# Sums of squares of three RMS norms: GpSimd adds chunks 0 to 5, TensorE sums three tiles over partitions instead of eight

## The edit

In norms 1, 2 and 4 ScalarE writes the square of chunk 0 in float32 into a tile of its own, `total` (t1 for norm 2, the new acc for norms 1 and 4). GpSimd adds the squares of chunks 1 to 4 to it in place, and writes the sum with chunk 5 as bf16 into the ring buffer of chunk 5. TensorE sums that tile and the squares of chunks 6 and 7: three matmuls for each tile of a norm instead of eight. ScalarE squares chunks 0 to 3 of all tiles first, then chunks 4 to 7 tile by tile. GpSimd's additions stand among its weight transfers, in its one stream of instructions. Norms 0 and 3 stay as they are.

```diff
@@ -86,19 +86,30 @@
 
 
 SQ = [(0, tt, c) for tt in TILES for c in CHUNKS]
-SQ += [(2, tt, c) for c in CHUNKS for tt in range(2)] + [(2, tt, c) for tt in (2, 3) for c in CHUNKS]
-SQ += [(g, tt, c) for g in (1, 3, 4) for tt in TILES for c in CHUNKS]
-SQ_SLOT = {k: n % 4 for n, k in enumerate(k for k in SQ if k[0] != 3)}
-SQ_BEFORE = {k: m for m, k in zip([k for k in SQ if k[0] != 3], [k for k in SQ if k[0] != 3][4:])}
+SQ += [(2, tt, c) for c in CHUNKS for tt in range(2)]
+for _g, _tiles in ((2, (2, 3)), (1, TILES), (3, TILES), (4, TILES)):
+    _first = 0 if _g == 3 else 4
+    SQ += [(_g, tt, c) for c in range(_first) for tt in _tiles] + [(_g, tt, c) for tt in _tiles for c in range(_first, 8)]
+
+
+ADDED = [(g, tt, c) for g, tt, c in SQ if g in (1, 2, 4) and 0 < c < 6]
+SUMMED = [(g, tt, c) for g, tt, c in SQ if g in (0, 3) or c > 4]
+RING = [(g, tt, c) for g, tt, c in SQ if g == 0 or g != 3 and c > 0]
+SQ_SLOT = {k: n % 4 for n, k in enumerate(RING)}
+SQ_BEFORE = dict(zip(RING[4:], RING))
 for _tt in TILES:
     for _c in CHUNKS:
         SQ_SLOT[3, _tt, _c] = _c
         if _tt:
             SQ_BEFORE[3, _tt, _c] = (3, _tt - 1, _c)
+STAT_ORDER = [(0, tt, c) for tt in TILES for c in CHUNKS]
+STAT_ORDER += [(2, 0, 5), (2, 0, 6), (2, 1, 5), (2, 1, 6), (2, 0, 7), (2, 1, 7)]
+STAT_ORDER += [(g, tt, c) for g, tt, c in SUMMED if (g, tt) in ((2, 2), (2, 3)) or g == 1]
+STAT_ORDER += [k for k in SUMMED if k[0] == 3] + [k for k in SUMMED if k[0] == 4]
 NT = [(g, tt) for g in NORMS for tt in TILES]
 
 
-SUMS_BEHIND = {4: ((1, 6), (1, 7)), 5: ((0, 0), (0, 1)), 6: ((0, 2), (0, 3), (0, 4)), 7: ((0, 5),)}
+SUMS_BEHIND = {4: ((1, 6), (1, 7)), 5: (), 6: (), 7: ((0, 5),)}
 
 
 def tile_by_tile(tiles):
@@ -400,6 +411,7 @@
 
     late = cst_at + 4 * C_WS
     r2 = alloc("r2", [128, 2, 512], F32, at=late)
+    acc = alloc("acc", [128, 4, 512], F32, at=late)
     an = alloc("an", [128, 2, 2, 2, 128], BF16, at=late + 4096)
     mrow = alloc("mrow", [8, 1024], BF16, at=late + 6144)
     cm = alloc("cm", [128, 128], BF16, at=wsb_at)
@@ -454,7 +466,8 @@
 
     sq_act = sig("sq_act", [k for k in SQ if act_squares(*k)])
     sq_dve = sig("sq_dve", [k for k in SQ if not act_squares(*k)])
-    stat_mm = sig("stat_mm", SQ)
+    stat_mm = sig("stat_mm", STAT_ORDER)
+    sq_added = sig("sq_added", ADDED)
     rs_ln = sig("rs_ln", NT)
     rs_ok = sig("rs_ok", NT)
     y_dve = sig("y_dve", [(g, tt, c) for g, tt in NT for c in CHUNKS])
@@ -540,6 +553,10 @@
         else:
             e.wait_ge(dn_add.sem, dn_add.at[0 if g == 1 else 1, 1, c, tt])
 
+    def total(g, tt):
+
+        return t1[:, tt % 2, :] if g == 2 else acc[:, tt, :]
+
     def ts(tt):
         return slice(tt * 512, (tt + 1) * 512)
 
@@ -580,17 +597,20 @@
 
         bank = bank_of("stat", tt)[:, :] if g == 3 else pb[STAT[g][tt % 2]]
         for c in cs:
-            if c == 0 and g == 3:
+            first = c == (0 if g in (0, 3) else 5)
+            if first and g == 3:
                 pe_take(e, "stat", tt)
-            elif c == 0 and tt >= 2:
+            elif first and tt >= 2:
                 e.wait_ge(rs_ln.sem, rs_ln.at[g, tt - 2])
-            if act_squares(g, tt, c):
+            if (g, tt, c) in ADDED:
+                e.wait_ge(sq_added.sem, sq_added.at[g, tt, c])
+            elif act_squares(g, tt, c):
                 e.wait_ge(sq_act.sem, sq_act.at[g, tt, c])
             else:
                 e.wait_ge(sq_dve.sem, sq_dve.at[g, tt, c])
             if (g, tt, c) == (0, 0, 0):
                 e.wait_ge(setup.sem, setup.at["ones"])
-            e.matmul(bank, lhsT=ones[:, :], rhs=(sqb3 if g == 3 else sqb)[:, SQ_SLOT[g, tt, c], :], start=c == 0,
+            e.matmul(bank, lhsT=ones[:, :], rhs=(sqb3 if g == 3 else sqb)[:, SQ_SLOT[g, tt, c], :], start=first,
                      stop=c == 7).then_inc(stat_mm.sem, 1)
 
     def pe_wait_y(e, g, tt, c):
@@ -674,8 +694,8 @@
             for k in range(16):
                 mm = e.matmul(pb[m % 6], lhsT=wo[:, k, :], rhs=uT[:, k, ts(tt)], start=k == 0, stop=k == 15)
             mm.then_inc(wo_mm.sem, 1)
-            if half == 0 and dc >= 1:
-                pe_sums(e, 2, tt, (dc - 1,))
+            if half == 0 and dc == 7:
+                pe_sums(e, 2, tt, (5, 6))
             if half == 1 and dc >= 4:
                 for back, c in SUMS_BEHIND[dc]:
                     if tt >= back:
@@ -916,10 +936,20 @@
 
     def square_slot_free(e, g, tt, c):
         if (g, tt, c) in SQ_BEFORE:
-            e.wait_ge(stat_mm.sem, stat_mm.at[SQ_BEFORE[g, tt, c]])
+            before = SQ_BEFORE[g, tt, c]
+            if before in ADDED and before[2] < 5:
+                e.wait_ge(sq_added.sem, sq_added.at[before])
+            else:
+                e.wait_ge(stat_mm.sem, stat_mm.at[before])
 
     def act_square(e, g, tt, c):
         wait_h(e, g, tt, c)
+        if g in (1, 2, 4) and c == 0:
+
+            if g == 2 and tt >= 2:
+                e.wait_ge(sq_added.sem, sq_added.at[2, tt - 2, 5])
+            e.activation(out=total(g, tt), in_=hT[:, c, ts(tt)], func=AF.Square).then_inc(sq_act.sem, 1)
+            return
         square_slot_free(e, g, tt, c)
         e.activation(out=(sqb3 if g == 3 else sqb)[:, SQ_SLOT[g, tt, c], :], in_=hT[:, c, ts(tt)], func=AF.Square).then_inc(sq_act.sem, 1)
 
@@ -977,12 +1007,7 @@
                         act_sincos(e, "sin", s_sin)
                 act_sincos(e, "cos", s_cos)
             else:
-                for c in CHUNKS:
-                    act_square(e, 2, 2, c)
-                act_rsqrt(e, 2, 2)
-                for c in CHUNKS:
-                    act_square(e, 2, 3, c)
-                act_rsqrt(e, 2, 3)
+                act_squares_by_tile(e, 2, (2, 3))
 
     def act_sincos(e, w, dst):
         e.wait_ge(angle.sem, angle.at[w, 5])
@@ -1009,10 +1034,16 @@
                 if n > 0:
                     act_gate(e, l, G, n - 1)
             act_gate(e, l, G, 43)
-        for tt in TILES:
-            for c in CHUNKS:
-                act_square(e, 1 if l == 0 else 4, tt, c)
-            act_rsqrt(e, 1 if l == 0 else 4, tt)
+        act_squares_by_tile(e, 1 if l == 0 else 4, TILES)
+
+    def act_squares_by_tile(e, g, tiles):
+        for c in range(4):
+            for tt in tiles:
+                act_square(e, g, tt, c)
+        for tt in tiles:
+            for c in range(4, 8):
+                act_square(e, g, tt, c)
+            act_rsqrt(e, g, tt)
 
     def act_gate(e, l, G, n):
         i = (44 * G + n) % R
@@ -1282,6 +1313,7 @@
         k, cols = ROPE[h, u], ts(UNITS[u][1])
         e.wait_ge(unit_mm.sem, unit_mm.at[h, u])
         if k == 0:
+            e.wait_ge(sq_added.sem, sq_added.at[1, 3, 5])
             e.wait_ge(cos_in.sem, cos_in.last)
             e.wait_ge(sin_in.sem, sin_in.last)
         if k >= 2:
@@ -1419,6 +1451,22 @@
                 o, ne = offs[name % (4 + i)]
                 e.dma_start(out=slots[i][:, 0:ne], in_=wts_d[:, o:o + ne]).then_inc(wx_landed[i].sem, 16)
 
+        def add_square(g, tt, c):
+
+            e.wait_ge(sq_act.sem, sq_act.at[g, tt, c])
+            if (g, tt, c) != ADDED[0]:
+                e.wait_ge(sq_added.sem, sq_added.at[g, tt, c] - 1)
+            square = sqb[:, SQ_SLOT[g, tt, c], :]
+            e.tensor_tensor(out=square if c == 5 else total(g, tt), in0=total(g, tt), in1=square, op=ALU.add).then_inc(sq_added.sem, 1)
+
+        def add_squares(g, tiles, cs):
+            for c in cs if cs[0] == 1 else ():
+                for tt in tiles:
+                    add_square(g, tt, c)
+            for tt in tiles if cs[0] == 4 else ():
+                for c in cs:
+                    add_square(g, tt, c)
+
         e.iota(io_f[:, :], pattern=[[1, 256]], base=0, channel_multiplier=-1, allow_small_or_imprecise_dtypes=True).then_inc(iota_done.sem, 1)
         e.iota(s_pcol[:, 0:1], pattern=[[0, 1]], base=0, channel_multiplier=1, allow_small_or_imprecise_dtypes=True).then_inc(iota_done.sem, 1)
         e.wait_ge(x_in[0, 0].sem, x_in[0, 0].last)
@@ -1428,14 +1476,23 @@
         load_through(("Wo0", 0))
         e.wait_ge(s_mm.sem, s_mm.at[0, 15, 1])
         e.iota(s_kf[:, :], pattern=[[1, SEQ]], base=0, channel_multiplier=0, allow_small_or_imprecise_dtypes=True).then_inc(iota_done.sem, 1)
+        for c in CHUNKS:
+            load_through(("Wo%d" % c, 0))
+            if 0 < c < 6:
+                for tt in range(2):
+                    add_square(2, tt, c)
         load_through(("Wo0", 1))
         e.wait_ge(s_mm.sem, s_mm.at[1, 15, 1])
         load_rest("Wo%d", "Wo", wxo, 4)
+        add_squares(2, (2, 3), (1, 2, 3))
         load_through(("Wup0_0", 0))
+        add_squares(2, (2, 3), (4, 5))
         load_through(("Wd0_1_0", 0))
         e.wait_ge(tap.sem, tap.at[0, 1, 43, "u0"])
         load_rest("Wd0_1_%d", 0, wxd, 4)
+        add_squares(1, TILES, (1, 2, 3))
         load_through(("Wqk0", 0))
+        add_squares(1, TILES, (4, 5))
         e.wait_ge(dn_mm.sem, dn_mm.at[0, 1, 7, 3])
```

(2 more changed lines are left out.)

## The program it belongs to

```python
D_MODEL = 1024; BATCH = 8; SEQ = 2048; DEPTH = 2; D_FF = 2816
def rms_norm(x, g):
    y = x * lax.rsqrt(jnp.mean(x * x, axis=-1, keepdims=True) + EPS)
    return y * g
...
def reference(x, ...):
    h = x
    for i in range(DEPTH):
        y = rms_norm(h, mix_norm[i])
        h = h + (gmlp_mixer(y, ...) if i == 0 else moba_mixer(y, ...))
        h = h + conv_ffn(rms_norm(h, ffn_norm[i]), ...)
    return rms_norm(h, final_norm)
```

## The kernel as it stood

| what | value |
|---|---|
| median of 3 runs (lowest, highest) | 1811.65 us (1798.05, 1983.77) |
| the profiled execution: its time, its span | 1790.57 us, 1789.0 us |
| cores of the profiled execution | 1779.2 to 1789.0 us |
| TensorE busy | 1677.0 us, 94% |
| VectorE busy | 1272.3 us, 71% |
| ScalarE busy | 996.5 us, 56% |
| GpSimd busy | 178.5 us, 10% |
| chain of work that ended last | TensorE 81%, VectorE 8%, issue 5%, DMA 3%, ScalarE 2% |

### Profiler output for the unedited kernel

One profiled execution on the slowest core, in us unless ns is written; L12 is line 12 of the kernel. 1 busy time (PEld: TensorE's weight loads), 2 busy tenths in 40 slices (PEclk: granted clock), 3 DMA queues, 4 the chain that ended last, 5 costly groups with the idle time before them and its releaser, 6 DMA issues.

```text
span 1789.0 us, 30030 instructions; the slowest of 8 cores (1779.2 to 1789.0 us)
## 1 busy us (share of the span) xinstructions
PE 1677.0 (94%) x9455; PEld 831.8 (46%) x9632; DVE 1272.3 (71%) x2048; ACT 996.5 (56%) x1719; POOL 178.5 (10%) x233
## 2 busy tenths in 40 slices
PE   5999999999999999999888889888799999999996
PEld 1454445444444444444456564655344444444442
DVE  4366426539995299954887876887689982699836
ACT  3742384238882088833355651666569960588713
POOL 0011101100000000010222220221000000000000
PEclk8999999999999999999999999999899999999998
DMA  8545544722222222151112223222022222222305
GB/s 216 106 61 89 98 84 65 122 39 36 36 33 37 46 46 36 29 114 18 19 42 47 55 51 69 52 58 58 1 48 36 33 33 37 47 47 33 50 9 188
DMA packets 45545, 103.99 MB, mean 58 GB/s; under 512 B 3728, under 2 KB 16016, under 8 KB 44752
## 3 DMA queue, kind: packets, MB, share of 16 engines
q0 software_dynamic: 23040, 68.17, 24.0%
q1 hardware_dynamic: 22352, 33.90, 6.0%
HBM read 159.59 MB, written 10.62 MB: 95 GB/s over the span
## 4 chain that ended last, share of the span: by engine, by line
PE 81%; DVE 8%; issue 5%; DMA 3%; ACT 2%; DVEq 0%; POOL 0%; ACTq 0%; SPq 0%; POOLq 0%
PE pb L713 17%; PE pair L713 17%; PE pair L733 10%; PE pb L733 7%; PE pair L640 6%; PE pair L675 4%; PE pair L626 4%; PE pb L789 3%; PE pb L830 2%; DMA mrep2d<-maskrows 2%; PE pb L626 2%; PE pb L890 2%; PE pb L593 2%; DVE r L1291 2%; PE pb L675 2%
## 5 line engine op out<-in xcount | busy, mean ns | idle before, releaser
L713 PE MATMUL pb<-yT,wslot 128*128 128x512 bf16 x1380 | 310.0, 380 | 2.5 <-DVE yT L1178 0.9
L713 PE MATMUL pair<-yT,wslot 128*128 128x512 bf16 x1380 | 309.8, 380 | 1.5
L1246 DVE SCALAR_TENSOR_TENSOR tu<-au,cst,tu 128x512 f32<-128x512 f32 x352 | 266.4, 757 | 16.4 <-ACT tu L1008 4.2
L1246 DVE SCALAR_TENSOR_TENSOR tg<-ag,cst,tg 128x512 f32<-128x512 f32 x352 | 265.9, 755 | 5.3 <-ACT tg L1008 4.9
L1053 ACT ACTIVATE pT<-pair 128x1024 bf16<-128x1024 f32 (+1 forms) x160 | 150.0, 939 | 149.9 <-PE pair L866 147.0
L713 PEld LDWEIGHTS pb<-yT,wslot 128*128 128x128 bf16 x1408 | 137.5, 98 | 168.0 <-issue 2.4
L713 PEld LDWEIGHTS pair<-yT,wslot 128*128 128x128 bf16 x1408 | 137.6, 98 | 166.2
L1413 POOL DMA_DIRECT2D wslot<-wts x148 | 83.3, 563 | 1215.4 <-PE pb L713 621.8
L924 ACT ACTIVATE sqb<-hT 128x512 bf16<-128x512 f32 x132 | 77.5, 622 | 212.8 <-DVE hT L1254 86.6
L1003 ACT ACTIVATE ag<-pair 128x512 f32<-128x512 f32 x88 | 52.5, 597 | 149.8 <-PE pair L713 149.3
L733 PE MATMUL pair<-actT,wslot 128*128 128x512 bf16 x603 | 134.4, 380 | 0.7
(11 more groups left out here) (137 smaller groups left out, 2388.3 us busy)
## 6 DMA issues: line engine op xcount, KB each, us to landing
wslot<-wts POOLq DMA_DIRECT2D x84, 512.0 KB, 6.2
wslot<-wts POOLq DMA_DIRECT2D x40, 256.0 KB, 4.1
wslot<-wts POOLq DMA_DIRECT2D x24, 352.0 KB, 4.9
hT<-xT SPq DMA_DIRECT2D x8, 1024.0 KB, 9.5
mrep<-maskrows SPq DMA_DIRECT2D x16, 384.0 KB, 9.0
outT<-hT SPq DMA_DIRECT2D x3, 2048.0 KB, 7.0
mrep<-maskrows SPq DMA_DIRECT2D x8, 512.0 KB, 8.5
wxd<-wts POOLq DMA_DIRECT2D x8, 352.0 KB, 8.2
```

What stands on the lines that cost most here:

```text
L713: mm = e.matmul(pb[bank], lhsT=wu[:, k, b, :], rhs=yT[:, k, ts(tt)], start=k == 0, stop=k == 7)
L1246: e.scalar_tensor_tensor(out=t[:, i, :], in0=a[:, lo:lo + 512], scalar=cw(l, chunk, k), in1=t[:, i, :], op0=ALU.mult, op1=ALU.add).then_in ...
```

## Measured

Run time went down by 0.73%.

The changed kernel takes 0.9927 of the time of the kernel before, 95% interval 0.9904 to 0.995: about 13 us less. Of the executions compared, the median is 1780.8 us (10 executions) against 1795.9 us (17), 15.1 us less. The median of all 21 executions of each, 1804.0 us after and 1796.57 us before, says something else, because 11 of those of the changed kernel and 4 of those of the kernel before were disturbed and are left out of every comparison here. The profiled execution took 1777.02 us; before, 1790.57 us.

A forecast was written before the change was run, and what follows sets the result against it. TensorE was taken as the limit where the change acts. Removed matmuls, 13 us, and a removed wait, 5 us, gave 18 us off runs between 1790 and 1812 us: 1783 us, eight times in ten between 1764 and 1803 us.

The forecast's parts named there:

- The matmuls, 60 x 0.216 = 13 us: Norms 1, 2 and 4: five of eight sums removed in each of 12 tiles, saving 13 us of TensorE.
- The wait for squares, 5 us: Sums of chunks 0 and 1 stand behind ACT's squares; removing that wait saves 2.2 us per norm, 5 us for all.
- GpSimd hides its additions: 60 additions of about 1.38 us hide in four passes over all tiles; chunk 5 decides, with no new TensorE wait.
- The path to chunk 5's sum: Residual addition, square, GpSimd and hand-overs take some 3.3 us behind chunk 5's matmuls; TensorE needs the result 4.75 us later.
- The additions' length: Each of GpSimd's 60 additions was put at about 1.38 us, as long as its rope additions.
- The forecast's way to end slower: In-place additions several times longer than the rope's: TensorE waits some 3 us per tile, weights come late, ending near 1825 us.
- no transfer issued behind the additions: Weight transfers issued behind GpSimd's additions were said to still have some four groups per tile to land.
- the tail behind the last output matmul: The tail behind the kernel's last matmul was said to stay; no size given.
- All of the 18 us on the path: The whole sum of removed matmuls and removed wait, 18 us, was said to come off the kernel's time.

## Looking back

### Why the prediction was right

The forecast was 18 us off, to 1783 us, between 1764 and 1803 us, with no change beyond 2% by far the likeliest. Measured were 0.9927 of the time before (0.9904 to 0.995), 1780.8 us in the median of the executions compared, against 1795.9 us before. That it came within 2 us of 1783 is in part luck: the forecast started from the middle of 1790 to 1812 us, 5 us too high, and took off 18 us where 13 to 15 us were gained, and the two errors go against each other. The main cause is that TensorE was the limit in the output projections ahead of norms 2, 1 and 4, and that its stream there lost 60 matmuls and a wait. These four stretches became 17.9 us shorter together (2.16, 2.68, 6.49 and 6.54 us).

**The matmuls, 60 x 0.216 = 13 us.** Right. With five sums per tile put back on TensorE and all else left changed, the four stretches grew by 11.8 us. The last tile's five, which came behind the last output matmul there and hid in the tail, stood ahead of it in the kernel before, and are another 1.1 us: 12.9 us.

**The wait for squares, 5 us.** Right. In the kernel before, the sums of chunks 0 and 1 stood in TensorE's stream ahead of the squares that ScalarE could have ready, and cost 1.6 us in the second tile of an MLP's norm and 0.3 us in the later ones. With those sums moved one group later, and nothing given to GpSimd, the three stretches that had the wait became 5.2 us shorter, 5.0 us of it the wait. So 5 of the 18 us are not owed to GpSimd at all: the order of the old sums gives them.

**GpSimd hides its additions.** Right. With the additions cut to a single column the four stretches stayed the same to the hundredth of a us. The path to chunk 5's sum was forecast at 3.3 us behind its matmuls and measured at 3.3 us in the last two tiles of an MLP's norm, 2.9 to 4.0 us over all; in an MLP's norm TensorE comes for it 0.55 us after it is ready in the second tile and 1.1 to 1.7 us after in the others. The additions' length was taken from the rotary additions, 1.38 us; the 60 take 1.27 us on average, 1.15 us where nothing disturbs them. But the room is small: with each addition made twice the kernel became slower than the one before by 0.9%, since the sums waited for GpSimd by up to 4.8 us, and since the weight transfers that stand behind the additions in GpSimd's stream came 5.5 us late. The forecast's way to end slower, additions several times as long and weights that come late, is a real one: twice as much work in the same stream sufficed to lose the whole gain. In the changed kernel itself TensorE waited for no transfer issued behind the additions, and the tail behind the last output matmul stayed, as forecast (17.0 us before, 17.1 us after).

**All of the 18 us on the path.** This step was off by 3 us. The attention stage, which the change leaves as it is but for one wait that was over before it, took 443.2 us in the profiled execution instead of 439.9 us. The loss goes with the granted clock: TensorE ran at half clock there (1.2 instead of 2.4 GHz) for 11.9 us per core before and 16.2 us after. Over the 56 cores of seven profiled kernels with the same attention stage its length is 430.1 us + 0.78 x the time at half clock, with a correlation of 0.93; 4.3 us more at half clock give 3.3 us. (The eighth, the changed kernel with a delay, is left out, as two of its cores ran for a long while at 0.81 of the clock.) But a correlation is not a price. Work that runs at half the clock loses half of its time, at most 2.1 us of the 4.3, and that fits TensorE's busy time in the stage, which grew by 1.8 us. The other 1.5 us are longer waits of TensorE, mostly for VectorE; whether the clock caused them or they the falls is not shown. One such place can be seen on two cores of the same execution of the changed kernel, in the timeline of TensorE behind the first attention scores, first core 3, then core 7:

```profile
878.92 1.01 PE L827 MATMUL pair<-ident,nm 128*8 128x128 bf16 x8 [2.31 <-DVE nm L1345]
879.87 1.35 PE L886 MATMUL pair<-qT,kT 128*128 128x256 bf16 x4
881.01 2.45 PE L809 MATMUL pb<-yT,wslot 128*128 128x512 bf16 x8
```

```profile
878.20 0.61 PE L827 MATMUL pair<-ident,nm 128*8 128x128 bf16 x8 [2.31 <-DVE nm L1345]
878.74 0.77 PE L886 MATMUL pair<-qT,kT 128*128 128x256 bf16 x4
879.35 1.89 PE L809 MATMUL pb<-yT,wslot 128*128 128x512 bf16 x8
```

Both wait 2.31 us for VectorE's mask; on core 3 the clock falls in that wait, and the same matmuls take 1.3 to 1.8 times as long. It fell there on 6 of 8 cores of the changed kernel and on none in the profiled execution before. It also fell on 7 of 8 cores when the kernel before was only delayed by 1.7 us far ahead of the stage, and on all 8 when only the old sums were moved. So the falls do not need the changed sums or GpSimd's additions. Nor do they follow from the time at which the stage comes: on one core the first scores of the delayed kernel began at 887.3 us, as in the kernel before, and the clock fell behind them in the one and not in the other.

The Trainium skill, "TensorE: Matmul & The Clock Gate", section "Part 1: The HAM clock gate", says that the gate's watch of TensorE's activity runs freely and does not begin with the kernel, so that at a kernel's start the point of the transition depends on where in it the first matmul falls. That the same holds for these falls would fit the wait of 2.31 us that had a fall on core 3 and none on core 7, but no run here shows it.

Over more executions the picture is the same: the average core took 1786.0 us before (13 executions, taken with the experiments) and 1770.9 us after (10), 15.1 us less, so some 3 us of the 17.9 are missing there too. That these 3 us are the clock's in those executions as well is not shown, as only one of each kernel has a trace, and both were quick ones: the profiled execution before took 1783.3 us on the average core, less than any of the 13, and the one after 1768.7 us, the least of the 10. What stays open is how much of the difference between two traces is the change's and how much that of two executions, and why more falls come in one than in another; with a delay of 1.3 us the changed kernel had them at other places, and a longer stage.

### What to carry to other kernels

Work that sits in the limiting engine's stream is worth its full length there, and a sum by matmuls of ones is such work; before it is moved to another engine, look whether it also stands too early behind a producer, since changing the order alone gave 5 of the 18 us here. An engine that is 10% busy may still have little room: what counts is how long its result is ready before the limiting engine comes for it (0.55 us in the tightest tile here), and what else, such as weight transfers, stands behind the new work in its stream. When the saved time does not all arrive, compare stretch by stretch, with the granted clock, before blaming the change: here a stage that does the same work as before took back 3 us. And take more than one trace of each kernel where a difference of 3 us matters.

### What the runs showed of the hardware

GpSimd's additions and those operations of VectorE that read two inputs from SBUF slow each other. In the changed kernel's timeline of the first gMLP output projection the same addition takes twice as long when it starts during such an operation (175.97), and not when it starts during one that is as wide but reads a single input (169.06):

```profile
169.06 1.22 DVE L1183 TENSOR_SCALAR s_ktmp<-s_sin 128x2048 int32<-128x2048 f32 x1
...
170.08 1.21 POOL L1460 TENSOR_TENSOR t<-t,sqb 128x512 f32<-128x512 f32 x1 [3.08 <-ACT sqb L954]
...
175.97 2.28 DVE L1187 SCALAR_TENSOR_TENSOR s_sin<-s_kf,s_sin 128x2048 f32<-128x2048 f32 x1
...
177.05 2.22 POOL L1460 TENSOR_TENSOR t<-t,sqb 128x512 f32<-128x512 f32 x1 [1.78 <-ACT sqb L954]
...
190.86 1.15 POOL L1460 TENSOR_TENSOR t<-t,sqb 128x512 f32<-128x512 f32 x1 [1.79 <-ACT sqb L954]
```

The addition at 177.05 ends at 179.27 us, 1.02 us after VectorE's operation at 178.25 us, as if it had waited for that one's end; the last starts clear of such an operation and takes 1.15 us. On all 8 cores each of the four additions that started during such a long two-input operation ended 1.0 us behind it. The other way, VectorE's scaling of a chunk took 0.791 us on average around norm 1 beside the additions and 0.745 us with the additions cut to one column; over the whole kernel the longest took 1.65 us with the full additions and 0.75 us with the cut ones. The Trainium skill, "SBUF — State Buffer", sections "Who interferes with whom" and "Summary: rules for kernel authors", says that the two engines share a pair of ports as an exclusive lock, which a VectorE operation with two SBUF inputs takes against a GpSimd operation that reads SBUF, and that the later one blocks until the first is done. The trace agrees, with the 2.22 us of the addition that came second.
